# Forget logits by tiles of tokens in the band v stage, their chain in the fox v stage, late vectors, the first norm by tiles, packed parts

## The diff under test

- The forget logits are no longer computed with the first chunk. In the band v stage each of the 4 token tiles of each of the 16 context tiles gets a product of 8 columns (high context by both weight parts) and one of 4 columns (low context by the high part), with the tokens as the loaded side. The result has tokens on the partitions, so the scratch trip of the logits goes.
- Their log-sigmoid moves behind the band v products and into the fox v stage; a transpose on TensorE after the first fox v part turns the rows, and join and running sum come two parts later. The copy of the gate rows no longer waits for them.
- The square sum of the recurrence's output goes to another bank, and the fox v stage waits for its square root.
- The vectors are loaded after the context, by SyncE's queue; ScalarE's queue issues the first context part and the forget weights; the loads of the masks `keep` and `first` start later.
- Each part of the context, `w_in` and `w_down` lies in one block in DRAM.
- In the first norm the first block is centred in two halves, its two tiles go one by one, and GpSimd takes three quarters of one low part where it had one half.
- 9 short products instead of 16 ahead of the first chunk.

```diff
-                project_t(U["x", i], i % 2, [(k, forget, k) for k in range(KT)] if i == 0 else ())
+                project_t(U["x", i], i % 2)
-                def forget(k):
-                    if k == 0:
-                        pe.wait_ge(wf_lo, 1)
-                    pe.matmul(PS[0:2 * NH, 7, :], WF8[:, k, :], XH[:, k, :], start=(k == 0), stop=False)
-                    mm = pe.matmul(PS[0:2 * NH, 7, :], WF8[:, k, :], XL[:, k, :], start=False, stop=(k == KT - 1))
-                    if k == KT - 1:
-                        mm.then_inc(z_done, 1)
+                def forget_hi(t, k, first=False):
+                    pe.matmul(PS[:, 3, 2 * NH * t:2 * NH * (t + 1)], XH[:, k, 128 * t:128 * t + 128], WF8[:, k, :], start=first, stop=False)
+                def forget_lo(t, k):
+                    mm = pe.matmul(PS[:, 3, 2 * NH * t:2 * NH * t + NH], XL[:, k, 128 * t:128 * t + 128], WF8[:, k, 0:NH], start=False, stop=(t == 3 and k == KT - 1))
+                    if t == 3 and k == KT - 1:
+                        mm.then_inc(z_done, 1)
 # v_part, for each token tile t
+                        forget = band and (n or t >= 2)
+                        if band and n == 0 and t == 2:
+                            pe.wait_ge(wf_lo, 1)
+                            pe.wait_ge(g_rows, 2)
                             pe.matmul(PS[:, bank, :], XH[:, k, tok], a, start=(k == 0), stop=False)
+                            if forget:
+                                forget_hi(t, k, first=(k == 0 and t == 2))
                             pe.matmul(PS[:, bank, :], XH[:, k, tok], b, start=False, stop=False)
+                            if forget:
+                                forget_lo(t, k)
                             mm = pe.matmul(PS[:, bank, :], XL[:, k, tok], a, start=False, stop=(k == KT - 1))
+                    if band and n == 0:
+                        for t in range(2):
+                            for k in range(4):
+                                forget_hi(t, k)
+                                forget_lo(t, k)
 # the stages on TensorE
-                keep_clock(6, 16)
+                keep_clock(6, 9)
-                        square_sum(0, 3)
+                        pe.wait_ge(g_t_ev, 2)
+                        square_sum(0, 5)
-                pe.wait_ge(g_t_ev, 2)
+                pe.wait_ge(sd, 1)
                 for n in range(4):
                     v_part(U["fox v", n], n, FOX_V_BANKS)
+                    if n == 0:
+                        pe.wait_ge(f_done, 1)
+                        pe.transpose(PS[0:ZC, 3, 0:128], ZZ[:, :], ident[:, :]).then_inc(z_t, 1)
 # ScalarE
+                act.dma_start(raw, part_of("x_ctx", 0, 0, W)).then_inc(arrived, 16)
+                act.dma_start(FRAW[:, :, :], io["w_forget"]).then_inc(wf_in, 16)
-                        act.wait_ge(z_done, 1)
-                        act.wait_ge(wf_lo, 1)
-                        act.activation(Z8[:, :], PS[0:2 * NH, 7, :], ACT.Copy).then_inc(z_copied, 1)
-                act.wait_ge(f_joined, 1)
 # VectorE, first norm
-                centred(0)
+                centred(0, 0, 256)
+                centred(0, 256, 512)
                 centred(2)
-                x1_odd(0)
-                x1_lo(0)
+                dve.wait_ge(tx, 1)
+                for k in range(2):
+                    dve.tensor_scalar(X1F[:, k, :], PS[:, 0, T * k:T * k + T], scalar(V_G1 + k), scalar(V_B1 + k), ALU.mult, ALU.add).then_inc(x1f, 1)
+                for k in range(2):
+                    dve.wait_ge(x1h, k + 1)
+                    dve.tensor_tensor(X1L[:, k, :], X1F[:, k, :], X1H[:, k, :].bitcast(F32), ALU.subtract).then_inc(x1l, 1)
 # GpSimd
-                pool.wait_ge(hi_done, X_PLACE[8] + 1)
+                pool.wait_ge(hi_done, PLACE["w", U["gate", 0]] + 1)
                 pool.dma_start(KEEP[:, :], io["keep"]).then_inc(lru_in, 16)
                 pool.dma_start(FIRST[:, :], io["first"]).then_inc(lru_in, 16)
+                pool.wait_ge(x1l, 2)
+                pool.tensor_tensor(lo_of(u, CW // 2, 1536), raw_of(n)[0][:, CW // 2:1536], WH[u % NW][:, CW // 2:1536].bitcast(F32), ALU.subtract).then_inc(up_half, 1)
 # SyncE, and the layout in DRAM
+        def part_of(name, i, a, b):
+            return bass.AP(tensor=io[name].tensor, offset=128 * (CW * i + a), ap=[[b - a, 128], [1, b - a]])
```

More of the change, by code:

```diff
@@ L84, in place_of_bank @@
     return next(n for n, (kind, i, a, b) in enumerate(RING) if (kind, i) == ("w", u) and a <= 512 * c < b)
+CONTEXT_FIRST, CONTEXT_LAST = (pick(n for n, c in enumerate(RING) if c[0] == "context") for pick in (min, max))
 X1_FIRST = RING.index(("w", 1, 0, 512))
@@ L176 @@
 BAND_V_BANKS, FOX_V_BANKS = (6, 7, 0, 1), (4, 5, 6, 7)
-V_WC, V_BC, V_BRA, V_BRX, V_LAM, V_H0, V_SC, V_GM, V_G1, V_B1, V_BF, V_G2, V_B2, N_V = 0, 32, 40, 48, 56, 64, 72, 96, 112, 128, 144, 145, 161, 177
+V_WC, V_BC, V_BRA, V_BRX, V_LAM, V_H0, V_SC, V_GM, V_G1, V_B1, V_BF, V_G2, V_B2, N_V = 0, 32, 40, 48, 56, 64, 72, 96, 112, 128, 144, 148, 164, 180
 def ready(what, n):
@@ L241, in encoder_step @@
         r.close()
+        r = Region()
+        r.sb("before_z", [128, NA * T])
+        VALID = r.sb("valid", [128, ZC])
+        ZZ, ZE, ZU, ZN = (r.sb(f"z_{n}", [128, ZC]) for n in ("sum", "exp", "u", "ln"))
+        ZR = r.sb("z_rows", [ZC, 128])
+        r.close()
+        r = Region()
+        r.sb("before_logf_window", [128, NA * T])
+        LFR = r.sb("logf_window", [NH, W])
+        r.close()
         YF = sb("y", [128, KT, T])
@@ L286, in encoder_step @@
         FRAW = r.sb("w_forget", [128, KT, NH])
[L287 to L293, removed]
         r.close()
@@ L355, in encoder_step @@
         PS = ctx.enter_context(nc.psum_tensor("psum", [128, 8, 512], F32))
-        ZD = nc.dram_tensor("z_scratch", [2 * NH, W], F32).ap()
         FD = nc.dram_tensor("logf_scratch", [NH, W], F32).ap()
@@ L378, in encoder_step @@
         q_rows, q_t, q_hi, q_lo = (sem(n) for n in ("q_rows", "q_t", "q_hi", "q_lo"))
-        z_done, z_copied, z_out, z_2_in, z_in, z_exp, z_u, z_ln = (sem(f"z_{n}") for n in ("done", "copied", "out", "parts_in", "in", "exp", "u", "ln"))
+        z_done, z_in, z_exp, z_u, z_ln, z_t, z_rows = (sem(f"z_{n}") for n in ("done", "in", "exp", "u", "ln", "transposed", "rows"))
         f_done, fd_out, fr_in, f_joined = (sem(n) for n in ("logf", "logf_out", "logf_rows_in", "logf_joined"))
@@ L452, in _ @@
                     if kind == "context":
-                        src = io["x_ctx"][:, a:b]
+                        src = part_of("x_ctx", 0, a, b)
                     elif kind == "gates":
@@ L456, in _ @@
                     elif i < U_O:
-                        src = io["w_in"][i, :, a:b]
+                        src = part_of("w_in", i, a, b)
                     elif i < U_UP:
-                        src = io["w_out"][128 * (i - U_O):128 * (i - U_O) + 128, :]
+                        src = part_of("w_out", i - U_O, a, b)
                     elif i < U_DN:
-                        src = io["w_up"][i - U_UP]
+                        src = part_of("w_up", i - U_UP, a, b)
                     else:
-                        src = io["w_down"][128 * (i - U_DN):128 * (i - U_DN) + 128, a:b]
+                        src = part_of("w_down", i - U_DN, a, b)
                     if kind == "context" or kind == "w" and a:
@@ L478, in _ @@
                             sp.wait_ge(k_out, 16 * 2 * NH)
-                    sp.dma_start(raw, src).then_inc(arrived, 16)
-                    if n == 1:
-                        sp.dma_start(FRAW[:, :, :], io["w_forget"]).then_inc(wf_in, 16)
+                    if n != CONTEXT_FIRST:
+                        sp.dma_start(raw, src).then_inc(arrived, 16)
+                    if n == CONTEXT_LAST:
+                        sp.dma_start(VEC[:, :], io["vectors"]).then_inc(vec_in, 16)
                 for b, (k0, k1) in enumerate(Y_BLOCKS):
@@ L542, in q_split @@
                     act.activation(QH[:, :, :], four_tiles(7), ACT.Copy).then_inc(q_hi, 1)
+                raw, arrived, _ = raw_of(CONTEXT_FIRST)
+                act.dma_start(raw, part_of("x_ctx", 0, 0, W)).then_inc(arrived, 16)
+                act.dma_start(FRAW[:, :, :], io["w_forget"]).then_inc(wf_in, 16)
                 act.wait_ge(eps_done, 1)
@@ L612, in _ @@
                 act.wait_ge(ss, 1)
-                act.activation(SD[:, :], PS[:, 3, 0:T], ACT.Sqrt, bias=eps_y[:, :], scale=ALPHA ** 2 / DA).then_inc(sd, 1)
+                act.activation(SD[:, :], PS[:, 5, 0:T], ACT.Sqrt, bias=eps_y[:, :], scale=ALPHA ** 2 / DA).then_inc(sd, 1)
                 next_hi(U["band v", 3])
+                act.wait_ge(z_in, 1)
+                chain(act.activation(ZE[:, :], ZZ[:, :], ACT.Abs))
+                act.activation(ZE[:, :], ZE[:, :], ACT.Exp, scale=-1.0).then_inc(z_exp, 1)
                 q_rows_copy(2, ("band q", 3))
+                act.wait_ge(z_u, 1)
+                act.activation(ZN[:, :], ZU[:, :], ACT.Ln).then_inc(z_ln, 1)
```

(101 more changed lines are left out.)

2 lines of the change are left out of this document (removed).

## The computation

```python
def _project(x, w_in, b_forget):
    a_x, a_g, bq, bk, bv, cq, ck, cv, cf = jnp.split(jnp.einsum('btd,de->bte', x, w_in), SPLITS, axis=-1)
    logf = jax.nn.log_sigmoid((cf + b_forget).astype(jnp.float32))      # 4 heads
    ...
# one layer
h = rg_lru(a_x); y_A = h * gelu(a_g)
y_B = band_attention(bq, bk, bv)
F = cumsum(logf);  y_C = softmax(q k^T * SCALE + F_q - F_k, causal) v    # "fox"
x = LN1(alpha * x + concat(rms(y_A), rms(y_B), rms(y_C)) @ w_out)
x = LN2(alpha * x + relu(x @ w_up)^2 @ w_down)
```

## Baseline

| what | before |
|---|---|
| median of 3 runs | 808.84 us (808.45 to 809.74) |
| the profiled execution: time, span | 803.94 us, 802.4 us |
| TensorE matmul, busy | 783.1 us (98%) |
| VectorE, ScalarE, GpSimd busy | 566.6, 488.9, 85.2 us |
| moved by DMA | 207.32 MB, mean 258 GB/s |
| granted TensorE clock, mean by core | 0.984 to 0.994 |

### Profiler output for the unedited kernel

How to read it: one execution, slowest core, us unless ns; L and a number is a source line. 1 busy time by engine, 2 the same in 40 slices (tenths; PEclk the granted TensorE clock), 3 DMA queues, 4 the chain that set the end, 5 groups by cost and what they waited for, 6 DMA issues and landing times.

```text
span 802.4 us, 10103 instructions; the slowest of 8 cores (797.1 to 802.4 us)
## 1 busy us (share of the span) xinstructions
PE 783.1 (98%) x3560; PEld 544.5 (68%) x3560; DVE 566.6 (71%) x491; ACT 488.9 (61%) x447; POOL 85.2 (11%) x83
## 2 busy tenths in 40 slices
PE   6999999999999999999999999999999999999996
PEld 4677777677788777886766666666666666666664
DVE  3587897874513455347868778888887888888886
ACT  4477877773311442236677677777776776677663
POOL 0113213221100110303402000000000000000000
PEclk8999999999999999999999899999999999999998
DMA  8994553447733455578999999999999999999980
GB/s 228 314 311 142 166 171 122 156 166 217 220 118 113 142 200 156 168 235 249 326 319 341 348 342 333 341 341 348 344 323 347 344 346 333 339 343 344 340 269 31
DMA packets 33281, 207.32 MB, mean 258 GB/s; under 512 B 4472, under 2 KB 5324, under 8 KB 10064
## 3 DMA queue, kind: packets, MB, share of 16 engines
q1 hardware_dynamic: 30608, 198.78, 74.3%
q0 software_dynamic: 2544, 7.84, 3.7%
q10 hardware_dynamic: 80, 0.06, 0.0%
HBM read 205.39 MB, written 1.26 MB: 258 GB/s over the span
## 4 chain that ended last, share of the span: by engine, by line
PE 75%; DVE 8%; ACT 5%; issue 4%; DMA 3%; POOL 3%; SPq 2%; DVEq 0%; ACTq 0%; POOLq 0%
PE psum L1495 25%; PE psum L1562 21%; PE psum L1259 6%; PE psum L1437 6%; PE psum L1310 3%; PE psum L1312 3%; PE psum L1311 3%; DMA raw<-in_w_in 3%; PE psum L1284 2%; DVE lo L798 2%; SPq L479 2%; POOL t L1184 2%; PE psum L1489 1%; POOL t L1182 1%; DVE r L842 1%
## 5 line engine op out<-in xcount | busy, mean ns | idle before, releaser
L798 DVE TENSOR_TENSOR lo<-raw,w_hi 128x2048 fp32r<-128x2048 f32 (+3 forms) x136 | 289.6, 2137 | 106.3 <-ACT w_hi L508 105.6
L508 ACT ACTIVATE w_hi<-raw 128x2048 fp32r<-128x2048 f32 (+3 forms) x138 | 242.5, 1764 | 126.0 <-PE psum L1312 42.0
L1495 PE MATMUL psum<-w_hi,h_parts 128*74 128x512 f32 x488 | 122.6, 392 | 0.0
L1495 PEld LDWEIGHTS psum<-w_hi,h_parts 128*74 128x74 f32 x488 | 69.6, 143 | 42.4
L1562 PE MATMUL psum<-w_hi,x_hi 128*74 128x512 f32 x256 | 81.0, 398 | 1.0 <-DVE lo L798 0.4
L1259 PE MATMUL psum<-x_hi,w_hi 128*128 128x512 f32 x192 | 77.5, 404 | 4.5 <-DVE x_lo L798 4.1
L1562 PE MATMUL psum<-w_hi,x_lo 128*74 128x512 f32 x256 | 80.6, 396 | 0.0
L1259 PE MATMUL psum<-x_lo,w_hi 128*128 128x512 f32 x192 | 76.5, 399 | 0.0
L1259 PE MATMUL psum<-x_hi,lo 128*128 128x512 f32 x192 | 76.3, 398 | 0.0
L798 DVE TENSOR_TENSOR lo_x<-raw_x,w_hi 128x2048 fp32r<-128x2048 f32 x23 | 52.7, 2291 | 11.5 <-ACT w_hi L508 11.5
L508 ACT ACTIVATE w_hi<-raw_x 128x2048 fp32r<-128x2048 f32 x23 | 44.1, 1916 | 17.4 <-PE psum L1495 10.2
(11 more groups left out here) (284 smaller groups left out, 1168.8 us busy)
## 6 DMA issues: line engine op xcount, KB each, us to landing
raw<-in_w_down SPq DMA_DIRECT2D x39, 1024.0 KB, 16.3
raw<-in_w_in SPq DMA_DIRECT2D x38, 1024.0 KB, 6.3
raw<-in_w_up SPq DMA_DIRECT2D x35, 1024.0 KB, 12.8
raw_x<-in_w_up SPq DMA_DIRECT2D x13, 1024.0 KB, 12.1
raw<-in_w_out SPq DMA_DIRECT2D x9, 1024.0 KB, 7.8
raw_r<-in_w_up SPq DMA_DIRECT2D x8, 1024.0 KB, 11.5
raw_r<-in_w_down SPq DMA_DIRECT2D x8, 1024.0 KB, 18.1
raw_x<-in_w_out SPq DMA_DIRECT2D x5, 1024.0 KB, 10.4
```

The costliest lines, as they stand in the source:

```text
L508: act.activation(WH[i % NW][:, a:b], raw, ACT.Copy).then_inc(hi_done, 1)
L798: dve.tensor_tensor(low, raw, high.bitcast(F32), ALU.subtract).then_inc(lo_done, 1)
L1495: mm = pe.matmul(PS[0:T, 4 + c, :], x, w[:, 512 * c:512 * c + 512], start=False, stop=False)
```

## Timing with the edit

Slower: a run takes 1.7% more time than it did.

The changed kernel takes 823.37 us (822.13 to 823.83) against 808.84 us (808.45 to 809.74) for the kernel before on the same chip: a ratio of 1.0172, 95% interval 1.0152 to 1.0192. It is 14.5 us slower, where 2.7 us were forecast, and outside the range. One execution of the kernel before, at 853.05 us, was in a slow state and is left out, as are four such executions of the experiments' kernels.

What follows compares the result with a forecast made beforehand. TensorE was taken to bound the kernel, except in the first 20 us, which wait for context transfers. 8.3 - 3.5 - 1 - 0.6 = 3.2 us longer, shaded to 2.7 us: 811.5 us, range 805 to 817 us.

Steps and rivals of the forecast that it cites:

- The direction: Whole kernel: slower by 2.7 us, at 811.5 us; chances slower 0.52, within 0.2% 0.20, faster 0.28.
- The short products: Band v stage: 128 added products of 8 or 4 columns at 65 ns each, 8.3 us longer, all on TensorE's path.
- a new wait only at the fox v stage: Gate on the fox v stage: no wait expected, as one v part of 48 products, 11 us, lies between.
- The front: First chunk: 32 forget products of 512 columns, 7.4 us, removed; 3 to 4 us of it gained.
- a little: Front: packed blocks and later vector and mask loads help a little, with no size of their own.
- The 1 us: Band v stage: most of the 1.4 us that v products wait on VectorE's splits goes, 1 us gained.
- The first norm: Half of one block's 0.68 us centring comes off ahead of the first transposes, the tile split helps: 0.6 us gained.

## Afterwards

### Why the prediction was wrong

The direction was right, and the size was not: 2.7 us forecast, 14.5 us measured. The main cause is the v stages of TensorE (band v, band q and fox v), 125.2 us against 103.1 us before. About 14 us of these 22 us are the 128 short forget products at 0.11 us each; 4.4 to 5.7 us, by core, are one wait, for ScalarE's copy of the gate rows; 2 to 4 us are products at half pace, at a lower clock behind that wait and, on five cores, again behind 16 short products in a row. With four short products left and the wait moved behind the first v part, the v stages took 103.1 us and the kernel 0.9899 of the time before (interval 0.9873 to 0.9926).

- **The short products, 8.3 us forecast, 13.5 to 14.1 us measured: the term that was mis-sized most.** At 0.11 us each 128 of them are 14.1 us; with the wait moved behind the first v part, on the one core whose clock did not fall, they made the v stages 13.5 us longer. That no neighbour hides them was right. The price was taken from transposes of gate rows, at 65 ns each, because they too move few columns. But the load records of those last 141 ns, and those of a load of 128 partitions by 128 columns about 190 ns. The trace of before had rows with the right load: the value products, 128 by 128 loaded and 74 columns moved, whose records (two for each product) come 8 in 0.93 us, 116 ns each. Removing 124 of the 128 took the v stages to 109.7 us and the kernel to 0.9973 of the time before.

Load rows of the kernel before (count, busy us, mean ns):

```profile
L1326 PEld LDWEIGHTS psum<-ident,gate_rows 74*128 74x128 f32 x8 | 0.7, 141 | 0.1
L1356 PEld LDWEIGHTS psum<-probs_t,v_band 128*128 128x128 f32 x32 | 4.0, 192 | 0.1
L1357 PEld LDWEIGHTS psum<-probs_t,v_band 64*128 64x128 f32 x8 | 1.2, 184 | 0.3
L1368 PEld LDWEIGHTS psum<-k_t_hi,q_t_hi 128*74 128x74 f32 x16 | 2.3, 143 | 2.2 <-issue 1.2
```

With 74, 8 or 4 columns moved a product with the full load took 116, 112 and 112 ns. The price goes with the columns loaded and not with the partitions: loads of 64 partitions by 128 columns (L1357) follow each other after 108 ns, and loads of 128 partitions by 74 columns (L1368), ahead of products that move 64 columns, after 64 to 65 ns. The transposes cost what a load of 74 columns costs, though the trace lists them with 128; why, no run shows. The Trainium skill ("TensorE: Matmul & The Clock Gate", section "LDWEIGHTS (loading the stationary operand)") puts a load at its columns divided by 1.2, in ns, whatever the depth: an estimate of 107 ns for 128 columns. The short products, at 110 to 112 ns, and the loads of 64 by 128 agree; the transposes, listed with 128 columns loaded, do not: for them the measured 65 ns stands.

- **The wait: missing from the sum.** The prediction looked for a new wait only at the fox v stage, and there was none. It did not look at the condition that the diff adds inside the first v part. The gate rows' copy was needed behind 48 products and 6 gate products before, and after 24 products now, while ScalarE still does the recurrence's steps and a weight split ahead of it. The trace of before had the copy 10.9 us behind the first v product, from which the wait comes out at about 6 us. With the same short products and the condition moved behind that part the wait was gone, the v stages took 119.0 us, and the kernel 1.0099 of the time before.

- **The clock behind the wait: missing too.** The granted clock fell to 0.50, the lower of its two levels (1.2 GHz), and was 0.50 for 6.6 us behind the wait on the slowest core. Over the two 10 us windows from 140 us it was 0.75 and 0.74 there, 0.82 and 0.83 on the slowest core of a second chip, and 1.00 in the windows on both sides. Three v products with two short ones took 1.70 us behind the wait and 0.92 us later: about 3 us in all on that core. With 32 short products in a row and no wait, the clock still fell on seven of the eight cores, for 3 to 7 us; their v stages took 118.1 to 119.8 us, and 116.6 us on the core where it did not fall.

- **The front, 3 to 4 us and 1 us forecast, 9.2 us measured: too small, for two causes.** Putting the 32 removed products back cost 4.7 us, near the forecast; that not all of their 7.4 us would be gained was right. Laying the context and weights out in DRAM as before cost 5.3 us, where the prediction had "a little": the first chunk ended on TensorE near 29 us with the old layout, and near 25.5 us with packed blocks. Both were measured at the start of the first v product, each alone. The 1 us, the wait of the v products for VectorE's splits, did come back: the 1.4 us of that wait are gone, and 1.1 us of them lay ahead of the first v product. What the later loads of vectors and masks gave was not measured alone.

- **The first norm, 0.6 us forecast, about 0.3 us measured.** From the last v product to the first down product the median over all cores fell by 1.4 us. But cores 0 to 3 of the profiled kernel before had a granted clock of 0.93 in parts of that stretch (400 to 426 and 440 to 480 us). On cores 4 to 7, at 1.00, it fell from 362.0 to 361.7 us; 0.2 us of that lie between the last product of the output projection and the first up product. What each edit gave was not separated.

- **The down stage, nothing forecast.** In the first measurement it grew from 177.1 to 182.9 us, with TensorE waiting for splits of late weights, at a stream of 335.6 GB/s. The same program on another chip had 177.2 us and 340.4 GB/s, and was still 1.0149 of the time before (1.0132 to 1.0166), 11.4 us. So this part does not decide the outcome; why the stream was slower is open.

The range of 805 to 817 us gave room to the front alone. It held neither a price of 0.11 us per short product nor a new wait; those two, and the clock, are what fell outside.

### What to carry to other kernels

Price a short product by a row with as many columns loaded, and of the same kind (a product, not a transpose), not by one that moves as few columns: turning 32 wide products into 128 short ones saved 4.7 us at the front and cost 14 us later. When a diff adds a condition in the middle of a stage, look up in the trace when what it waits for ends and what stands ahead of it in its engine's order. A wait of about 5 us on the engine that bounds the kernel cost more than its length here, as the clock fell with it: with the short products all but left out, the wait of 4.5 us made the v stages 6.6 us longer.

### What the runs showed of the hardware

- What a short product cost went with the columns loaded, not with the columns moved: 112 to 116 ns for 128 columns loaded and 74, 8 or 4 moved. Loads of 64 partitions by 128 columns took as long as the full ones (184 and 192 ns by their records), loads of 128 partitions by 74 columns 143 ns.
- The granted clock fell also without a wait: 32 short products back to back, 3.6 us, were followed on seven of eight cores by a granted clock of 0.50 for 3 to 7 us, with products 0.43 us apart instead of 0.23 us. Behind four such products it stayed at 1.00 on every core. The cores ran the same program: one core's clock did not fall.
- The same program had a weight stream of 335.6 GB/s on one chip and 340.4 GB/s on another. The last long stage of TensorE took 182.9 us at the lower rate and 177.2 us at the higher one.
- Blocks that lie in one piece in DRAM brought the start of the first v product forward by 5.3 us, at a stage where the transfers were saturated with either layout (a DMA share of 0.95 to 1.03 from 10 to 40 us, by core). TensorE's waits for the split context fell from 7.6 to below 5 us.
